# RG-LRU pieces: the input product moved from GpSimd to VectorE, the squares from GpSimd to ScalarE

**Trace summary.** The page is one execution under the profiler, slowest core; times in us unless marked ns, Lnnn a source line. Parts: engine busy times, 40 slices in busy tenths (PEclk is TensorE's granted clock), DMA queues, the critical chain, the costliest instruction groups (busy, mean ns, idle before and its releaser), DMA issues.

```text
span 2478.7 us, 44428 instructions; the slowest of 8 cores (2448.5 to 2478.7 us)
## 1 busy us (share of the span) xinstructions
PE 2024.6 (82%) x15198; PEld 1198.8 (48%) x15198; DVE 1126.4 (45%) x1896; ACT 1118.1 (45%) x2168; POOL 454.1 (18%) x501
## 2 busy tenths in 40 slices
PE   4258896767746999999998889877865899999996
PEld 3134554534423666666654445544432466665543
DVE  5245663347754413523521556545765442452342
ACT  1356674557744313512521477666764431341221
POOL 0110233346450000000001012234645000000000
PEclk8578998788857999999999889988975899999998
DMA  9995986774442222332442714555453122243352
GB/s 206 229 142 88 102 91 89 104 97 75 82 135 69 103 85 86 142 133 83 153 120 72 120 19 57 76 85 81 83 116 117 68 103 69 96 135 128 111 179 85
DMA packets 201481, 261.15 MB, mean 105 GB/s; under 512 B 68080, under 2 KB 158768, under 8 KB 188976
## 3 DMA queue, kind: packets, MB, share of 16 engines
q0 software_dynamic: 155312, 87.25, 27.9%
q1 hardware_dynamic: 36592, 143.79, 17.5%
q10 hardware_dynamic: 9360, 27.26, 2.9%
HBM read 299.91 MB, written 70.25 MB: 149 GB/s over the span
## 4 chain that ended last, share of the span: by engine, by line
PE 68%; DMA 8%; issue 6%; ACT 6%; DVE 6%; POOL 4%; DVEq 0%; ACTq 0%; POOLq 0%; SPq 0%
PE psum L534 43%; PE psum L936 19%; DMA LXS<-xc 4%; ACT BUF L1409 2%; DMA AW<-ada_w 1%; PE psum L725 1%; DMA AH<-ada_w 1%; POOL LXB L1929 1%; DMA ST<-x 1%; DVE GSC L953 1%; ACT GRS L1409 1%; DVE GPL L964 1%; ACT H L1409 1%; DVE LE L964 1%; PE psum L733 1%
## 5 line engine op out<-in xcount | busy, mean ns | idle before, releaser
L534 PE MATMUL psum<-H,RING 128*128 128x384 bf16 (+2 forms) x2816 | 481.9, 334 | 22.1 <-ACT H L1409 22.1
L534 PEld LDWEIGHTS psum<-H,RING 128*128 128x128 bf16 x2816 | 277.5, 99 | 221.9 <-issue 30.3
L936 PE MATMUL psum<-A1Y,RING 128*128 128x384 bf16 (+2 forms) x2112 | 359.3, 331 | 6.2 <-DVE XT L961 6.2
L961 DVE SCALAR_TENSOR_TENSOR XT<-psum,MOD,XT 128x384 f32<-128x384 f32 (+2 forms) x176 | 104.3, 626 | 464.0 <-PE psum L936 402.4
L1409 ACT ACTIVATE TM<-psum 128x384 f32<-128x384 f32 (+2 forms) x352 | 175.9, 500 | 299.4 <-PE psum L534 176.0
L936 PEld LDWEIGHTS psum<-A1Y,RING 128*128 128x128 bf16 x2112 | 206.2, 98 | 156.8 <-issue 11.5
L953 DVE TENSOR_TENSOR A1Y<-TM 128x384 bf16<-128x384 f32 (+2 forms) x264 | 149.6, 571 | 191.9 <-ACT TM L1409 191.7
L953 DVE TENSOR_TENSOR GSC<-psum,CB 128x1024 bf16<-128x1024 f32 x108 | 131.7, 1219 | 135.8 <-PE psum L705 89.7
L1409 ACT ACTIVATE H<-XT 128x384 bf16<-128x384 f32 (+2 forms) x88 | 42.5, 525 | 266.8 <-DVE XT L961 266.8
L534 PE MATMUL psum<-BUF,WO 128*128 128x384 bf16 (+2 forms) x704 | 124.0, 339 | 8.1 <-DVE BUF L961 8.1
L534 PE MATMUL psum<-LXB,GW 128*128 128x512 bf16 (+1 forms) x80 | 32.2, 490 | 120.3 <-POOL LXB L1929 113.9
(11 more groups left out here) (227 smaller groups left out, 3465.0 us busy)
## 6 DMA issues: line engine op xcount, KB each, us to landing
RING<-w1s SPq DMA_DIRECT2D x48, 1024.0 KB, 5.7
RING<-w2s SPq DMA_DIRECT2D x48, 1024.0 KB, 5.8
w1s<-mlp_w POOLq DMA_DIRECT2D x16, 1024.0 KB, 13.6
w2s<-mlp_w POOLq DMA_DIRECT2D x16, 1024.0 KB, 10.8
XT<-xs ACTq DMA_DIRECT2D x5, 3072.0 KB, 13.9
AW<-ada_w POOLq DMA_DIRECT2D x12, 1024.0 KB, 28.0
AH<-ada_w POOLq DMA_DIRECT2D x24, 512.0 KB, 9.2
xs<-XT ACTq DMA_DIRECT2D x3, 3072.0 KB, 12.1
```

The source lines that it names most:

```text
L534: inst = e.matmul(out, lhsT=lhsT, rhs=rhs, start=(i == 0), stop=(i == len(pairs) - 1))
L936: inst = e.matmul(ps(b * 512, n), lhsT=v3(RING[i % NR], 256)[:, f % 16, kt * 128:(kt + 1) * 128], rhs=a1t(l, f, t0 - p0, n), start=(f == 0 ...
L961: return e.scalar_tensor_tensor(out=out, in0=in0, scalar=sc, in1=in1, op0=op0, op1=op1)
```

**Old kernel.**

- median of 3 runs: 2480.89 us
- lowest, highest: 2476.84, 2616.56 us
- profiled execution: 2480.22 us
- its span, slowest core: 2478.7 us
- busy: PE, DVE, ACT, POOL: 82%, 45%, 45%, 18%
- granted TensorE clock, slowest core: 0.890
- window 373 to 700 us (layer 0): PE, DVE, ACT, POOL busy: 227.73, 165.18, 195.25, 145.55 us
- the same window: granted clock: 0.81
- window 1640 to 1900 us (layer 1): PE, DVE, ACT, POOL busy: 181.74, 159.51, 169.42, 133.89 us
- share of the span on the chain that ended last: DMA LXS<-xc: 4%
- the same: POOL LXB L1929: 1%

**Computes.**

```python
def rglru_scan(xc, h0, gate_w, gate_b, lam):
    ...
    r = jax.nn.sigmoid(gates[0])
    i = jax.nn.sigmoid(gates[1])
    log_a = -LRU_C * r * jax.nn.softplus(-lam)
    a = jnp.exp(log_a)
    b = jnp.sqrt(-jnp.expm1(2.0 * log_a)) * (i * xc)
    a_cum, h = lax.associative_scan(_lin_combine, (a, b), axis=1)
    h = h + a_cum * h0[:, None, :]
    return h, h[:, -1]
...
    y_raw = jnp.concatenate([ya[0] + ya[1], yb[0] + yb[1], yc[0] + yc[1]], axis=-1)
...
    y = head_rmsnorm(y_raw, head_norm_g) * gate
```

**Patch.** The product of a piece's input factor with its input (LE times LXS) goes from the head of GpSimd's step to VectorE's step, right ahead of the scan of the same piece and behind the second masking of the step's attention scores. The squares of the summed directions go from GpSimd's `lru_both` to ScalarE, at the end of its step's RG-LRU part. With the product gone, the cast is the first RG-LRU piece in GpSimd's step; its place among the others is as before. The waits name the new engines, that of the LXS load among them.

```diff
                 if k >= 2:
-                    e.wait_ge(*g_lu.at('b', l, k - 2))
+                    e.wait_ge(*v_lu.at('b', l, k - 2))
                 e.dma_start(out=LXS[k % 2][:, 0:n], in_=xc_d[a, :, t0:t0 + n]).then_inc(*d_lx[k % 2].landed(l, k))
...
             def lru_sums(k):
-                e.wait_ge(*g_lu.at('sq', l, k))
+                e.wait_ge(*a_lu.at('sq', l, k))
...
+            def lru_products(k):
+                w = CHUNKS[unit_of(k)[3]][1]
+                E = LE[k % 2][:, 0:w]
+                e.wait_ge(*d_lx[k % 2].at(l, k))
+                e.wait_ge(*a_lu.at('rt', l, k))
+                tt(E, E, LXS[k % 2][:, 0:w], ALU.mult).then_inc(*v_lu.up('b', l, k))
...
                 if nt > 2:
                     masked(on, 1)
                 if 0 <= lk - 1 < NK:
+                    lru_products(lk - 1)
                     lru_scan(lk - 1)
...
+            def lru_squared(k):
+                w = CHUNKS[unit_of(k)[3]][1]
+                e.wait_ge(*g_lu.at('h', l, k))
+                if k % 10 > 5:
+                    e.wait_ge(*pe_lu.at('s', l, k - 1))
+                act(LSQ[:, 0:w], held(l, k), AF.Square).then_inc(*a_lu.up('sq', l, k))
...
                 if 0 <= lk + 1 < NK:
                     lru_decays(lk + 1)
+                if 0 <= lk - 1 < NK and unit_of(lk - 1)[1] == 1:
+                    lru_squared(lk - 1)
...
-            def lru_products(k):
-                w = CHUNKS[unit_of(k)[3]][1]
-                E = LE[k % 2][:, 0:w]
-                e.wait_ge(*a_lu.at('rt', l, k))
-                e.tensor_tensor(out=E, in0=E, in1=LXS[k % 2][:, 0:w], op=ALU.mult).then_inc(*g_lu.up('b', l, k))
...
-                if k % 10 > 5:
-                    e.wait_ge(*pe_lu.at('s', l, k - 1))
-                e.wait_ge(*g_lu.at('h', l, k))
-                e.tensor_tensor(out=LSQ[:, 0:w], in0=held(l, k), in1=held(l, k), op=ALU.mult).then_inc(*g_lu.up('sq', l, k))
...
-                if 0 <= lk - 1 < NK:
-                    lru_products(lk - 1)
```

More of the change, by code:

```diff
@@ L1267, in lru_scan @@
                 e.wait_ge(*a_lu.at('a', l, k))
-                e.wait_ge(*g_lu.at('b', l, k))
+                e.wait_ge(*v_lu.at('b', l, k))
                 scan(x, f, x, start).then_inc(*v_lu.up('h', l, k))
```

**Effect.** Change in run time: +4.0%.

The changed kernel takes 2583.56 us against 2480.01 us, a ratio of 1.0405 (95% interval 1.0325 to 1.0486). Between the medians that is 104 us more, by the ratio about 100 us, where 120 us more had been forecast (2600 us). The forecast's range, 2525 to 2665 us, holds it.

The account below looks back on a forecast made before the run. The prediction took the loop of product, LXS refill, cast and TensorE gates as the bound: up to 5.1 us in 36 pieces, 184 us, less a third, about +120 us, giving 2600 us, range 2525 to 2665 us.

Parts of the forecast that it names:

- the product's place sets the start of the transfer: Token-mixer stage: the LXS refill may start only when the product two pieces earlier has read the slot.
- the gates would start some 5.4 us behind: TensorE's gates after the old scan start: product 0.7 us, transfer 3.8, cast 0.6 and handoffs; near 653.6 instead of 648.4.
- they had stood at it before, 0.2 us behind: Kernel before, one timeline: gates start at 648.38 us, VectorE's scan at 648.18 us.
- the cast came close to one median transfer (3.8 us) behind the product's end: GpSimd, kernel before: product starts at 641.48 us, cast at 646.12 us, close to one median transfer behind the product's end.
- the loop closes over TensorE: Scan's period goes from 10.9 us to about 16, repeating: up to 5.1 us in 36 pieces, 184 us.
- two thirds of the bound would be lost: Of up to 5.1 us a piece, about 3.3 us is lost, +120 us in all.
- the third taken off: Discount on the 184 us: VectorE clears its queue while TensorE stands, and wide steps hold slack.
- the squares are off the path: GpSimd loses the squares, ScalarE gains a square; neither is on the refill loop.
- a shorter list on GpSimd might hide the later transfer: Rival: GpSimd's in-order queue holds most steps; losing about 2.3 us hides the refill, about 2470 us; faster by over 2%: 0.06.

**Why the prediction was right, and where its sizes were off.**

The main cause: the product is the last reader of its input buffer, and the buffer's next transfer waits for it. At the head of GpSimd's step it let the transfer start 4.5 us ahead of VectorE's scan (median over pieces 7 to 19 of the 20 pieces, numbered from 0, of each layer). Right ahead of the scan, it lets the transfer start only 0.03 us ahead of it. The cast and TensorE's gate matmuls follow the transfer, and TensorE's waits for the cast grew from 113.9 to 203.6 us. That is 89.7 us more, beside 93.4 us between the spans of the two profiled executions. The kernel before with nothing changed but one wait added, which holds the transfer until the second masking of the attention scores, loses 3.66% (ratio 1.0366, interval 1.0325 to 1.0406), against 4.05% for the change (1.0325 to 1.0486).

Point by point:

- That the product's place sets the start of the transfer, and not the engine that makes it: right for the loss. Put behind the first masking instead of the second, and still on VectorE, the product left the time of the kernel before (2489.96 us, ratio 0.9988, interval 0.9969 to 1.0006). Put back on GpSimd, with the squares on ScalarE in both, it gave 0.9946 (0.9929 to 0.9962), so engine and remaining place together are worth 0.4% at this spot.
- That the gates would start some 5.4 us behind the point where VectorE used to begin the scan and now begins the product: right on the average of pieces 7 to 19 of both layers (median 4.9 us, mean 5.5 us). That they had stood at it before, 0.2 us behind, held for the one row that was read: the mean over the same pieces was 2.3 us, as 10 of these 26 casts already waited for the transfer.
- That the cast came close to one median transfer (3.8 us) behind the product's end: the distance is so, 3.4 us, but the transfer did not make it. It took 1.9 us and had landed 1.4 us before the cast, which stood behind another pass of GpSimd.
- That the loop closes over TensorE and so repeats, with a period of about 16 us for 10.9 us and up to 5.1 us a piece as its bound: right. At the place of the row with 10.9 us the period became 15.4 us. From the scan of piece 10 to that of piece 15 the two layers went from 67.7 and 69.2 us to 91.6 and 90.8 us, 4.6 us a piece over 10 pieces.
- That two thirds of the bound would be lost, 3.3 us in each of 36 pieces, 120 us in all: near in sum, wrong in its spread, and the third taken off was in part luck. The loss was 3.1 us a piece over the last 14 pieces of a layer (from the scan of piece 5 to that of piece 19), and 0.9 us over the first five. The discount was argued from VectorE clearing its queue and from slack in wide steps, which no run tested. The traces show another reason: pieces 7 to 19 started from a mean of 2.3 us and not from 0.2 us, and from 2.3 to 5.5 us is 3.2 us a piece. The forecast let one timeline from the second half stand for all pieces. In the first half the cast can stand in GpSimd's list behind the product that finishes an attention output and needs ScalarE (in one step that product started at 468.84 us and the cast at 470.06 us, with no wait for the transfer), and that hides the later transfer. In the second half that output product stands behind the cast, and there all 26 casts of the changed kernel waited for the transfer, 130.6 us in place of 43.7 us. At the stage's end the kernel before was already waiting for it (8.2 and 5.0 us in two pieces of layer 0), so less was left to lose.
- That the squares are off the path: right as far as the loss goes, but not neutral. With the squares put back on GpSimd and the product left on VectorE the ratio was 1.0391 (1.0353 to 1.0429), no different from the change's. With the product back on GpSimd and the squares left on ScalarE it was 0.9946 (0.9929 to 0.9962), so the move of the squares gives 0.5% where the transfer is not late. Which wait it shortens was not isolated.
- That a shorter list on GpSimd might hide the later transfer and bring 2470 us: it fell. GpSimd's busy time dropped from 454.1 to 376.5 us, but it waited 143.0 us for the transfer instead of 53.4 us: the shorter list hid nothing. Only with the product back on GpSimd did the shorter list show, as the 0.5% above.
- One term was missing from the sum: TensorE's clock. Over the last 14 pieces of each layer, which took 86.5 us more in all, TensorE stood more and was granted less: 0.73 and 0.72 of full speed against 0.77 and 0.79, a mix of its levels of 2.4 and 1.2 GHz. Its matmuls were busy 153.33 and 149.92 us instead of 144.12 and 139.58, 19.5 us more (the same work but for 7 and 6 instructions at the bounds). How much of this lengthened the chain and how much fell where TensorE had time was not isolated. The Trainium skill, "TensorE: Matmul & The Clock Gate", Part 1, has the throttled state as the default and activity as what releases it; the traces agree: the kernel with only the transfer held back, whose work was not touched, was granted 0.73 over both stretches, and its matmuls were busy 17.9 us longer in them.

On the transfer, the Trainium skill, "DMA: Bandwidth & Descriptors", section "Anatomy of one DMA — SWDGE (gpsimd) path", counts a fixed part of about 2.0 us and a part by size for a transfer issued by GpSimd. Those here are issued by SyncE. In the changed kernel the shortest took 2.0 us, no more than that fixed part alone, and the median was 3.3 us. A late transfer is thus late by microseconds, however small the pass in front of it (0.68 us).

**What to carry to other kernels.**

Before an operation is moved, look for what its end releases: here a pass of 0.68 us frees a buffer, and its place in the step is worth about 100 us (4%), while its engine, with the place kept early, is worth 0.4% at most. The last reader of a buffer that a transfer refills belongs as early in its engine's list as its input allows, and an engine with time to spare (VectorE was busy 45% of the span) is no help if the pass stands behind work that comes late in the step. A cheap test of such a loop is to add to the kernel before the one wait that the move implies, and to move nothing else.

**What was not expected of the hardware.**

- The product takes 0.68 us on VectorE and 1.27 us on GpSimd (median of a 128x512 f32 pass), yet with the product early on VectorE the whole kernel is not faster (ratio 0.9988).
- VectorE's passes in this stage are shorter when the stage waits more. Means of all 128x512 passes, the kernel before:

```profile
L964 DVE TENSOR_TENSOR_SCAN LE<-LR,CAR,LE 128x512 f32<-128x512 f32 x32 | 44.4, 1386 | 0.0
L961 DVE SCALAR_TENSOR_TENSOR LE<-LE,LI 128x512 f32<-128x512 f32 x32 | 33.8, 1056 | 1.7 <-issue 1.1
```

The kernel before with the transfer held back, its passes unchanged on both engines:

```profile
L966 DVE TENSOR_TENSOR_SCAN LE<-LR,CAR,LE 128x512 f32<-128x512 f32 x32 | 40.8, 1274 | 0.0
L963 DVE SCALAR_TENSOR_TENSOR LE<-LE,LI 128x512 f32<-128x512 f32 x32 | 24.1, 754 | 1.7 <-issue 1.1
```

The second pass takes 754 ns in place of 1056 ns for the same work, and 753 ns in the changed kernel. The trace of the kernel before parts these passes in two. The 15 that no elementwise pass of GpSimd (TENSOR_TENSOR) overlapped took 693 ns at most; the 17 that one overlapped took 1377 ns on the mean, 7 beside the output product and 10 beside the sum and the squares of the two directions. GpSimd's output product took 2.17 us at 648.69 us, beside such a pass, against a median of 1.27 us. With the late transfer fewer of them meet: 8 in the changed kernel and 3 in the one with the transfer held back. That the two engines slow each other down when they overlap fits these numbers, but no run isolated it.
